# Four modulation blocks summed over their row chunks on VectorE instead of TensorE

### Which function is being tuned?

```python
for l in range(DEPTH):                                   # D = 1024, mod_w: (2, D, 6 * D)
    mod = silu(cond) @ mod_w[l] + mod_b[l]               # 6144 columns: 12 blocks of 512 in each layer
    sh1, sc1, g1, sh2, sc2, g2 = split(mod, 6)
    h = rms(x, norm_g[l, 0]) * (1 + sc1) + sh1
    out = ab_mixer(h, ...) if l % 2 == 0 else hyena(h, ...)
    x = x + g1 * out
    h = rms(x, norm_g[l, 1]) * (1 + sc2) + sh2
    x = x + g2 * moe(h, router_w, router_b, w_gate[l], w_up[l], w_down[l])   # 16 experts, top 2 of one group
```

### Which lines change?

For blocks 5, 6, 15 and 19 VectorE multiplies each of the eight row chunks by the streams' silu values (one scalar per partition) and adds them up into two sums of 128 x 512, one for each stream; the first lies in free memory, the second in the first chunk of the block's own ring slot. TensorE then only adds each sum over the partitions, with a stationary matrix `pick` that has ones in the column of the stream: 8 products instead of 32. The chunks are spread over VectorE's program (block 5 in three pieces, block 6 in one, block 15 in three, block 19 in one chunk for each of eight steps of the Hyena loop). The rows move: 5 from projection 4 to the third part of projection 5, 6 from projection 5 to the first part of projection 6, 7 from the first to the second part of projection 6; 4, 15 and 19 stay. `take_mod(5)` and `take_mod(6)` move back in VectorE's program. Two semaphores become one (`m_half` goes into `m_add`), with the counts changed to match.

```diff
@@ -63,12 +63,11 @@
 for _j in range(7):
     for _c in range(4):
         SCHED += [("proj", _j, _c)] + _GAPS.get((_j, _c), [])
-        if _j >= 3 and _c < 2:
-            SCHED += [("RS"[_c], _j + 1)]
+        SCHED += {(3, 0): [("R", 4)], (5, 2): [("F", 5)], (6, 0): [("F", 6)], (6, 1): [("R", 7)]}.get((_j, _c), [])
 SCHED += [("R", 8), ("U", 1, 1), ("sc", 1), ("R", 9), ("ex1",), ("o",), ("R", 12), ("oss",), ("pT", 1), ("sc", 0),
           ("ob",), ("ex0",), ("pv", 1), ("op", 0), ("pT", 0), ("op", 1), ("R", 13), ("oT", 1), ("op", 2),
           ("hy", 0), ("pv", 0), ("op", 3), ("oT", 0), ("R", 14), ("sin",), ("op", 4),
-          ("hy", 1), ("op", 5), ("op", 6), ("R", 15), ("op", 7)]
+          ("hy", 1), ("op", 5), ("op", 6), ("F", 15), ("op", 7)]
 
 
 
...
@@ -182,6 +181,7 @@
 H0_DVE = [(0, 1), (4, 5)]
 H0_ACT = [(2, 3), (6, 7)]
 MOD_TURN = {m: i for i, m in enumerate(sorted(MOD_AT, key=MOD_AT.get))}
+FOLDED = [5, 6, 15, 19]
 LAST_MODS = [(10, 11), (22, 23)]
 
 
...
@@ -393,6 +394,11 @@
 
         def unit(n):
             return ring[:, n % RING, :].rearrange("p (k c) -> p k c", k=KD)
+
+        def fold_sums(m):
+
+            first = {5: A["S1"][:, 1024:1536], 6: A["S1"][:, 1536:2048], 15: A["S1"][:, 0:512], 19: t1[:, 0:512]}[m]
+            return first, unit(MOD_AT[m])[:, 0, :]
 
         def down_unit(n):
             return ring[:, n % RING, :].rearrange("p (k c) -> p k c", k=KF)
...
@@ -585,6 +591,9 @@
 
             nc.gpsimd.memset(seg[:].rearrange("p (c t) -> p c t", t=CHUNK)[:, :, 0:1], 0.0).then_inc(q["g_const"], 1)
             nc.gpsimd.memset(csil[:], 0.0).then_inc(q["g_const"], 1)
+            link(pool, "g_chain", nc.gpsimd.memset(pick[:], 0.0))
+            for s in range(NS):
+                nc.gpsimd.memset(pick[:, s, s:s + 1], 1.0)
             link(pool, "g_chain", nc.gpsimd.memset(rw[:], 0.0))
             nc.gpsimd.memset(tri16[:, 1], 1.0).then_inc(q["g_const"], 1)
             nc.gpsimd.memset(att[0], 0.0).then_inc(q["g_const"], 1)
...
@@ -969,6 +978,24 @@
                 bias = V("mod_b")[:, 48 * l + j:48 * l + j + 4].rearrange("p (j o) -> p j o", o=1).broadcast_to([P, 4, NS])
                 L(v.tensor_tensor(modT[:, l, j:j + 4], mrow(m).rearrange("p (b c) -> p b c", b=4)[:, :, 0:NS], bias, ALU.add))
 
+            def fold(m, ks):
+
+                w = unit(MOD_AT[m])
+                if 0 in ks:
+                    dve.wait_ge(q["a_cs"], 1)
+                    arrived(dve, MOD_AT[m])
+                for k in ks:
+                    for s, acc in enumerate(fold_sums(m)):
+                        c = csil[:, k, s:s + 1]
+                        if k == 0:
+                            ins = v.tensor_scalar(acc, w[:, 0, :], c, None, ALU.mult)
+                        else:
+                            ins = v.scalar_tensor_tensor(out=acc, in0=w[:, k, :], scalar=c, in1=acc, op0=ALU.mult, op1=ALU.add)
+                    if k == KD - 1:
+                        ins.then_inc(q["d_fold"], 1)
+                    else:
+                        L(ins)
+
             def scales(n):
 
                 l, i = n // 2, n % 2
...
@@ -1075,6 +1102,7 @@
                 decays(d)
 
             take_mod(4)
+            fold(5, range(0, 3))
             dve.wait_ge(q["a_qksq"], 1)
             v.tensor_reduce(small[:, 0:20], sqk.rearrange("p (n c) -> p n c", c=HD), AX.X, ALU.add).then_inc(q["d_var"], 1)
             dve.wait_ge(q["a_qksd"], 1)
...
@@ -1103,14 +1131,16 @@
                     L(ins)
             ins.then_inc(q["d_qk"], 1)
 
-            take_mod(5)
+            fold(5, range(3, 6))
             dve.wait_ge(q["a_proj"], QA + 1)
             for d in range(2):
                 v.tensor_tensor(E[d], E[d], A["q"], ALU.mult).then_inc(q["d_aq"], 1)
             for d in range(2):
                 v.tensor_tensor(B[d], B[d], A["q"], ALU.mult).then_inc(q["d_q2"], 1)
 
-            take_mod(6)
+            fold(5, range(6, 8))
+            fold(6, range(8))
+            take_mod(5)
             for d in range(2):
                 dve.wait_ge(q["t_att"], d + 1)
                 a4 = att[d].rearrange("p (n t) -> p n t", t=T)
...
@@ -1128,6 +1158,7 @@
                 ins = v.tensor_tensor(fwd[rows, :, ts], fwd[rows, :, ts], bwd[rows, :, ts], ALU.add)
             ins.then_inc(q["d_att"], 1)
 
+            take_mod(6)
             take_mod(7)
             dve.wait_ge(q["state_in"], 48)
             for d in range(2):
...
@@ -1186,8 +1217,11 @@
                                 small[:, sums:sums + 8].rearrange("p (h o) -> p h o", o=1).broadcast_to([P, 8, HD]),
                                 ALU.mult).then_inc(q["d_o"], 1)
                 if s:
+                    fold(15, range(0, 3))
                     take_mod(13)
+                    fold(15, range(3, 5))
             router_weights(0)
+            fold(15, range(5, 8))
             take_mod(14)
             take_mod(15)
 
...
@@ -1195,7 +1229,7 @@
 
                 for b in parts:
                     if units is None:
-                        dve.wait_ge(q["m_add"], 4 * l + b + 1)
+                        dve.wait_ge(q["m_add"], 5 * l + b + 2)
                     elif b % 2 == 0:
                         dve.wait_ge(q["t_x"], 2 * l + b // 2 + 1)
                     else:
...
@@ -1461,6 +1495,8 @@
                                     ALU.mult).then_inc(q["d_zz"], 1)
                 if j in (4, 7, 16):
                     take_mod({4: 17, 7: 18, 16: 19}[j])
+                if 8 <= j <= 15:
+                    fold(19, (j - 8,))
                 if 19 <= j <= 22:
                     spectral((j - 19) // 2, (j - 19) % 2)
             for s in range(NS):
...
@@ -1541,6 +1577,20 @@
                         ins = mm(mod_bank(m)[32 * g:32 * g + 32, 0:128], csil[:, k, :],
                                  unit(n)[:, k, :].rearrange("p (b g c) -> p b g c", b=4, g=4)[:, :, g, :],
                                  start=(k == 0), stop=(k == KD - 1))
+                used(ins, n)
+
+            def folded_row(m):
+
+                n = MOD_AT[m]
+                pe.wait_ge(q["d_fold"], FOLDED.index(m) + 1)
+                pe.wait_ge(q["g_const"], 8)
+                pe.wait_ge(q["d_mod"], MOD_TURN[m])
+                if m == 15:
+                    pe.wait_ge(q["hy_a"], 2)
+                for s, acc in enumerate(fold_sums(m)):
+                    for g in range(4):
+                        ins = mm(mod_bank(m)[32 * g:32 * g + 32, 0:128], pick[:, s, :],
+                                 acc.rearrange("p (b g c) -> p b g c", b=4, g=4)[:, :, g, :], start=(s == 0), stop=(s == 1))
                 used(ins, n)
 
             norm(0)
...
@@ -1774,6 +1824,8 @@
                     early_half(a[0], (0, 2, 1, 3), a[1])
                 elif what == "R":
                     mod_row(*a)
+                elif what == "F":
+                    folded_row(*a)
                 elif what == "at":
                     if a[0] == 0:
                         pe.wait_ge(q["a_qkT"], 1)
...
@@ -2136,7 +2188,7 @@
                     if s:
                         pe.wait_ge(q["d_mod"], 20)
                     else:
-                        mod_row(19)
+                        folded_row(19)
                     pe.wait_ge(q["d_zz"], KD)
                     for k in range(KD):
                         ins = tr(bank(2 * s, 2)[:, k * 128:k * 128 + 128], z4[:, k, s, :], ident)
```

More of the change, by code:

```diff
@@ L243, in build @@
         csil = sb("csil", [P, KD, 32])
+        pick = sb("pick", [P, NS, 32])
         eps = sb("eps", [P, 1])
@@ L369, in build @@
             t_log a_htm d_lg a_re d_mask t_pos t_ST d_ST t_htm
-            m_add m_half m_xg a_xg d_xg a_sg d_hid m_hT a_hT d_hT a_y d_y
+            m_add m_xg a_xg d_xg a_sg d_hid m_hT a_hT d_hT a_y d_y
             d_flag d_scl0 up_low_in up_low_free down_low_in down_low_free hy_l hy_a hy_r hy_s hy_f hy_fd hy_k a_k t_u a_u d_uc d_zz t_zt a_zt a_zd t_spec a_spec
-            d_spec t_y d_r t_fin a_fin d_fin d_chain a_chain g_chain""".split()
+            d_spec t_y d_r t_fin a_fin d_fin d_chain a_chain g_chain d_fold""".split()
         q = {n: sem(n) for n in names}
@@ L866, in take_last @@
                 def take_last():
-                    act.wait_ge(q["m_half"], l + 1)
+                    act.wait_ge(q["m_add"], 5 * l + 1)
                     nc.scalar.copy(y[:, 0:512], bank(6)).then_inc(q["a_y"], 1)
@@ L2013, in down @@
                             if last and 2 in fs and half == 0:
-                                ins.then_inc(q["m_half"], 1)
+                                ins.then_inc(q["m_add"], 1)
                         if 0 in fs:
```

### Where does the old version spend its time?

One profiled execution on the slowest core, in us unless ns is written; L12 is line 12 of the kernel. 1 busy time (PEld: TensorE's weight loads), 2 busy tenths in 40 slices (PEclk: granted clock), 3 DMA queues, 4 the chain that ended last, 5 costly groups with the idle time before them and its releaser, 6 DMA issues.

```text
span 837.6 us, 13390 instructions
## 1 busy us (share of the span) xinstructions
PE 810.8 (97%) x5780; PEld 507.3 (61%) x5780; DVE 279.3 (33%) x586; ACT 175.3 (21%) x307; POOL 37.9 (5%) x67
## 2 busy tenths in 40 slices
PE   4999999999999999999999999999899999999997
PEld 3877778986555355525546888798653554355534
DVE  2255524415632121212125844581641212121213
ACT  4066014411501110111014112300411101110111
POOL 4100100030300000000000000000120000000000
PEclk8999999999999999999999999999999999999999
DMA  9999875986799999999999979366589999999992
GB/s 342 370 338 367 301 257 201 375 285 223 300 404 425 423 420 425 428 418 425 425 413 385 348 253 336 115 234 268 207 341 419 423 425 421 425 422 424 428 418 112
DMA packets 69221, 292.54 MB, mean 349 GB/s; under 512 B 4017, under 2 KB 6182, under 8 KB 48628
## 3 DMA queue, kind: packets, MB, share of 16 engines
q1 hardware_dynamic: 67156, 289.70, 87.7%
q10 hardware_dynamic: 1248, 1.08, 0.5%
q0 software_dynamic: 768, 1.04, 0.4%
HBM read 290.10 MB, written 1.70 MB: 348 GB/s over the span
## 4 chain that ended last, share of the span: by engine, by line
PE 82%; DMA 10%; DVE 6%; ACT 1%; issue 1%; SPq 0%; DVEq 0%
PE ps L1978 23%; PE ps L2008 11%; DMA ring<-in_moe_w_up 9%; PE ps L2123 7%; PE ps L1951 6%; PE ps L1541 5%; PE ps L1604 4%; PE ps L2023 4%; PE ps L1738 3%; PE ps L1598 3%; PE ps L1826 3%; PE ps L1579 3%; PE ps L2119 1%; DVE xT L1206 1%; PE ps L1725 1%
## 5 line engine op out<-in xcount | busy, mean ns | idle before, releaser
L1978 PE MATMUL ps<-ring,arena 128*64 128x512 f32 x832 | 224.1, 593 | 3.8 <-DMA ring<-in_moe_w_up 3.6
L1978 PEld LDWEIGHTS ps<-ring,arena 128*64 128x64 f32 x832 | 71.9, 137 | 112.6 <-issue 110.1
L2008 PE MATMUL ps<-ring,arena 128*64 128x512 f32 x512 | 113.4, 595 | 0.5 <-ACT arena L855 0.5
L2008 PEld LDWEIGHTS ps<-ring,arena 128*64 128x64 f32 x512 | 35.3, 137 | 66.6 <-issue 64.0
L1328 DVE SCALAR_TENSOR_TENSOR arena<-ps,arena 128x256 f32<-128x256 f32 x32 | 20.0, 669 | 154.8 <-PE ps L1978 154.8
L2123 PE MATMUL ps<-hs,ring 128*128 128x256 f32 x320 | 70.3, 380 | 0.0
L2123 PEld LDWEIGHTS ps<-hs,ring 128*128 128x128 f32 x320 | 60.5, 190 | 9.3 <-issue 1.4
L1951 PE MATMUL ps<-arena 128*128 (+1 forms) x512 | 60.5, 276 | 0.0
L1951 PEld LDWEIGHTS ps<-arena 128*128 128x128 f32 x512 | 58.6, 192 | 2.1 <-issue 1.6
L1978 PE MATMUL ps<-hs,arena 128*64 128x512 f32 x128 | 56.3, 593 | 0.0
L1338 DVE TENSOR_TENSOR arena<-ps,arena 128x512 f32<-128x512 f32 x28 | 18.0, 686 | 97.6 <-ACT arena L861 97.6
(11 more groups left out here) (312 smaller groups left out, 869.5 us busy)
## 6 DMA issues: line engine op xcount, KB each, us to landing
ring<-in_moe_w_up SPq DMA_DIRECT2D x64, 1024.0 KB, 18.5
ring<-in_moe_w_down SPq DMA_DIRECT2D x64, 1024.0 KB, 15.1
ring<-in_mod_w SPq DMA_DIRECT2D x24, 2048.0 KB, 13.5
ring<-in_moe_w_gate SPq DMA_DIRECT2D x20, 2048.0 KB, 15.9
hs<-in_moe_w_gate SPq DMA_DIRECT2D x8, 2048.0 KB, 17.6
ring<-in_hy_in_w SPq DMA_DIRECT2D x6, 2048.0 KB, 14.7
ring<-in_ab_in_w SPq DMA_DIRECT2D x4, 2048.0 KB, 12.8
arena<-in_moe_w_gate SPq DMA_DIRECT2D x4, 2048.0 KB, 16.8
```

The costliest lines, as they stand in the source:

```text
L1978: ins = mm(bank(4 + w)[e * 64:e * 64 + 64, :], xg[:, k, e * 64:e * 64 + 64], weights[:, k, :], start=(k == 0), stop=(k == KD - 1))
L2008: ins = mm(bank(6 + half)[e * 64:e * 64 + 64, :], hidT[:, f, e * 64:e * 64 + 64], down_unit(n + 4 + e)[:, f, half * 512:half * 512 + 512], ...
```

### What were the times without the change?

| | before |
|---|---|
| time, median of 3 runs (lowest to highest) | 840.19 us (838.76 to 841.77) |
| profiled execution: its time, its span | 839.53 us, 837.6 us |
| TensorE matmul, weight load: busy share | 97%, 61% |
| VectorE, ScalarE, GpSimd: busy share | 33%, 21%, 5% |
| chain that ended last, by engine | TensorE 82%, DMA 10%, VectorE 6% |
| DMA, mean over the span | 349 GB/s |

### Did it help?

Change in run time: -0.55%.

The changed kernel takes 835.94 us (median of 7 runs, 834.68 to 837.84) against 840.19 us (7 runs, 837.93 to 842.01); ratio 0.9945, 95% interval 0.9931 to 0.9959. The profiled execution, at 837.84 us (span 836.0 us), is the slowest of the seven, so its parts are read one by one and not by its end.

What follows compares the result with a forecast made beforehand. The prediction took TensorE to bound the kernel where the change acts; 5.6 us saved less 1.0 and 0.6 us of waiting gave 4.0 us, so 836.2 us, with 833.8 to 840.0 us holding it 8 times in 10.

Steps and rivals of the forecast that it cites:

- The saving of a row: TensorE's modulation rows: a folded row takes 0.47 us, giving back 1.41 us per block, 5.6 us for four.
- VectorE's sums: On VectorE: a 128x512 sum takes about 0.75 us, a row chunk about 1.47 us, a block about 11.2 us.
- the case that the forecast named as the strongest against it: 128x512 sums take 0.9 us, blocks 5 and 6 are some 4 us late, time about 843 us; no separate chance given.
- VectorE's room: Blocks 5 and 6 fit VectorE's idle 4.70 us before the query-key reduction and 12.01 us before the masked copies.
- The waits for VectorE: TensorE waits about 1.0 us at the second filter layer for block 14, about 0.6 us at block 19's row.
- The carry to the end: Expert stages: earlier TensorE frees ring slots and starts weight loads earlier, so the 4.0 us gain should reach the end.

### Why the prediction came out, and what it left out

The prediction said 836.2 us and 835.94 us was measured. Its forecast of the time held, by two terms that were both over-sized (5.6 us of TensorE work against 5.18 us, 1.6 us of waiting against 1.21 us); that they cancel is luck. And the time stands on a condition that the forecast didn't see.

- **Main cause.** TensorE set the pace ahead of the experts, and the change takes work from it. A whole row stood in the chain of waits with 1.88 us, a folded one stands there with 0.57 us, so each block gives back 1.31 us. From the first projection to the first expert product the kernel went from 198.96 to 195.86 us, 3.10 us less: blocks 5, 6 and 15 by 1.31 us are 3.93 us, less 0.75 us of waiting. Block 19 stands in the second layer, with 0.64 us in place of 1.89 us and 0.46 us of waiting, and the Hyena mixer was 0.79 us shorter up to its last output products. The two stretches give 3.89 us; the medians differ by 4.25 us. With the order of the changed kernel but all four rows whole on TensorE the stretch took 198.96 us and the time was that of before (ratio 1.0003, 0.9987 to 1.0018): the order gains nothing.
- **The saving of a row** was forecast as 1.41 us, at the pace of a whole row's instructions (0.47 us for 16). It was 1.31 us for three blocks, as the 16 instructions took 0.57 us in the chain of waits, and 1.25 us for block 19. Over four blocks this term was 5.18 us and not 5.6 us.
- **VectorE's sums.** Forecast: 0.75 us for one of 128x512, from the times for 256 and 1024 columns. Measured: 0.746 and 0.760 us by group. A row chunk took 1.45 us from its start to the next one's (forecast 1.47 us), and block 6 took 11.0 us (forecast 11.2 us). Block 5 was ready 1.45 us ahead of its row (forecast 1.5 us) and block 6 0.8 us ahead (its last sum ended at 114.46 us, its row began at 115.28 us, without a wait), so the case that the forecast named as the strongest against it, sums of 0.9 us and a time of about 843 us, didn't arise. One reading of VectorE's room was off: the forecast put all that was left of block 5 into the 12.01 us of idle time ahead of the masked copies, but three of its chunks stood in an idle time of 4.50 us further ahead. The copies still started 1.55 us later than before (114.91 and 113.36 us), and TensorE didn't wait for them. The Trainium skill's page "VectorE: DVE Perf Modes" (The perf-mode tier table) puts a float32 tensor-scalar in a faster mode than a tensor-tensor; the trace agrees: a block's first chunk, a tensor-scalar, took 0.48 to 0.49 us a sum, the other seven, whose instruction reads two tensors, 0.75 us.
- **The waits for VectorE** were named at the right places, but over-sized: 1.0 us forecast for the second filter layer, which needs block 14 and found it taken late behind block 15's last sums, 0.75 us measured; 0.6 us for block 19, 0.46 us measured. Together 1.21 us and not 1.6 us. The sum is then 5.18 - 1.21 = 3.97 us, as the forecast 4.0 us. With only two of eight chunks summed (the other six left out) both waits were gone: the stretch ahead of the experts was 0.81 us shorter than with all eight, and the Hyena mixer, up to its last output products, 0.54 us. That kernel took 834.26 us.
- **The carry to the end.** Forecast: an earlier TensorE starts the loads earlier, so the gain stands whole. The expert loads were indeed issued 2.64 us earlier in the profiled execution (the first up load at 190.31 us, before at 192.95 us), and with four rows multiplied twice in the mixer (7.04 us more of it in the profile) layer 0's expert stage didn't get shorter (214.16 us, before 213.75 us). The time of that kernel, ratio 1.0066 (1.0044 to 1.0088), doesn't tell a whole carry (1.0084) from about half of one (1.0045) by itself. In the changed kernel's profiled execution TensorE waited 5.7 us for expert loads, before 3.6 us, and the two expert stages were 2.22 us longer; with the same blocks folded and 96 waits on a value already reached, or 48 small products, at the head of TensorE's program it waited 3.4 and 4.0 us there. So some executions give back a part, and that it is the shift that makes them do so isn't shown.
- **What the step on the carry left out.** Whether the gain stands at the end also hangs on where TensorE's instructions lie. Blocks 5 and 6 folded alone made the mixer 2.60 us shorter and the kernel slower (843.2 us, ratio 1.0022, 1.0006 to 1.0038): behind layer 0's last expert product TensorE waited 3.60 us on nothing that the profile names, then ran 16 products in 6.75 us at a granted clock of 0.54. With 96 small products at the head of TensorE's program, in time that it idles anyway, the wait was gone and the kernel took 838.42 us (ratio 0.9976, 0.9959 to 0.9993). With 48 such products ahead of the changed kernel the wait appeared in it (3.56 us), and its gain was gone: 840.75 us, ratio 1.0007 (0.999 to 1.0024). As it stands the changed kernel lies well, and so did the kernel before; nothing in the forecast secured that, and for the forecast it is luck.

That the late instructions are fetched late is inferred, not seen. The profiles without the wait show a transfer on an instruction queue some 4 us after the start of layer 0's last down product; the three with it (blocks 5 and 6 alone, the same with 192 waits at the head, and the changed kernel with 48 products at the head) show none there, but one 3 to 14 us ahead of that start. It is the queue whose count of transfers goes with the length of TensorE's program: 39 before, 37 after the change, 41 with four rows multiplied twice. The Trainium skill's page "Runtime: NRT & Kernel Launch" (Instruction fetch mechanics) says that the sequencer streams its program in 16 KiB blocks of 256 instructions by a DMA queue of its own, and that a taken branch out of the blocks that it holds has to wait for a fetch. That fits: between layer 0's last expert products and the products that wait, the program holds a conditional block (`with pe.If(more > 0)`) of which no product runs in any of these traces, so that it is branched over; the instruction transfers are shown with 0.02 MB; and 96 instructions more were enough to bring the wait in. For the crossing of a block's boundary the Trainium skill's page calls the cost mostly hidden; the wait here was 3.55 to 3.60 us, with a lower clock behind it. Which block is late, and why, stays open.

### What carries over to other kernels?

Where the matmul engine sets the pace and VectorE idles, a matrix-vector product can be split: multiply and add over the row chunks on VectorE, and only the sum over partitions on TensorE. Place the sums where VectorE idled, and count the gap ahead of each hand-over: sums that don't fit into it turn into a wait (here six sums of 0.75 us stood where VectorE had idled 2.04 us, and TensorE waited 0.75 us). Read each stage's length between fixed marks, beside the total time: a stage that came out as counted and a total that didn't point to something else, and a change of instruction count alone can move a kernel by 4 to 5 us of 840 us.

### What did the runs show of the hardware?

- An idle time of TensorE of 3.6 us cost more than itself: the 16 products behind it took 6.75 and 5.11 us at a granted clock of 0.54 and 0.72, where in the kernel before two groups of eight took 1.97 and 2.01 us at 1.00.
- Two products of 128x256 took 1.24 us at a granted clock that is 0.51 over their stretch, and 0.71 us at 1.00, in executions of kernels that are alike there.
- 192 waits on a value already reached stood in the profile as 96 instructions more, and the first product started at 11.20 us in place of 7.10 us; 96 products of 128x4 took 2.72 us there and fitted into the idle time ahead of the inputs (1.13 us of it were left).
